# A two-sequence hybrid encoder layer on one core: low-rank blocks in four batches between half units of q and k, and one compressed-projection unit of 416 columns

## The chip, the core and the metric

The kernel runs on one core of a Trainium2 chip (trn2). Five engines take part: TensorE (PE) multiplies into PSUM, VectorE (DVE) and ScalarE (ACT) work on vectors, SyncE (SP) issues most loads, and ScalarE's own queue issues the stores of intermediate results. GpSimd does next to nothing. The metric is the device time of one execution, in microseconds.

## What is computed

One encoder layer is applied to two sequences of 1024 tokens with 1024 features. The changed part is the input phase: the normalised input is projected to q, k and v of mixer A and to two compressed vectors and a rotary key of mixer B, which low-rank weights then expand. Cut to what matters:

```python
hn = rmsnorm(x, g_attn)
proj = hn @ w_in
qa, ka, va, c_q, c_kv, k_rope = jnp.split(proj, splits, axis=-1)
qa = rope(qa.reshape(b, s, N_HEADS_A, HEAD_DIM_A))
ka = rope(ka.reshape(b, s, N_HEADS_A, HEAD_DIM_A))
o_a = dilated_attention(qa, ka, va).reshape(b, s, WIDTH_A)
qb = (rmsnorm(c_q, g_q_lora) @ w_uq).reshape(b, s, N_HEADS_B, QK_NOPE_DIM + QK_ROPE_DIM)
kv = (rmsnorm(c_kv, g_kv_lora) @ w_ukv).reshape(b, s, N_HEADS_B, QK_NOPE_DIM + V_HEAD_DIM)
...
mix = jnp.concatenate([rmsnorm(o_a, g_out_a), rmsnorm(o_b, g_out_b)], axis=-1) @ w_o
x = x + mix
u = depthwise_conv(rmsnorm(x, g_ffn) @ w_up, w_conv, b_conv)
gate, val = u[..., :D_FF], u[..., D_FF:]
x = x + (jax.nn.silu(gate) * val) @ w_down
```

## The kernel before

Each float32 operand is split into a high part (a cast on ScalarE, names ending in `_hi`) and a low remainder (a subtraction on VectorE, `_lo`), and each product is made of three matmuls: high by high, high by low, low by high. The two sequences run one after the other; in each, four phases follow: input projections, attention, output projection, MLP. Each engine runs its own program in the order written, and semaphores tie them together; no scheduler is involved.

The input phase has these stages.

- **Compressed projection** (`unit`, lines 457 to 496). Eight tiles of 128 tokens. TensorE transposes the next tile of x (L455), multiplies the tile by 256 columns of weights (`wc_hi[0]`, 24 matmuls) and then by 160 (`wc_hi[1]`, 24 more), and transposes the normalised c of the tile before (L475). ScalarE copies the products to `cr` (L836, L838) and takes their squares; VectorE normalises `cr`, rotates the rotary key, then makes the low half of the next x tile (`act_lo`, L1123) and normalises the tile after it (`xnorm`, L1117). At tile 5 ScalarE and VectorE also split the weights `w_uq` (L848, L1191), at tile 6 `w_ukv`.
- **Low-rank blocks** (`lora_block`, lines 500 to 533). Thirty blocks of 512 columns, fifteen for each half of the tokens: two rotary query blocks of 6 matmuls, four query blocks of 6, four key blocks of 3, the transposed rotary keys (L529), and four value blocks of 3. Block i lies in PSUM bank (i + 4) mod 6. ScalarE writes its high half to one of six SBUF slots (`block_hi`, L890, `values_hi`, L896), VectorE the low half (`block_lo`, L1203 and L1205, `values_lo`, L1211), and ScalarE's queue stores the slot to HBM two blocks later (`write_out`, L876, L878). A block may start when the low half of the block five before it is in its slot (`in_slot`). The two rotary blocks go through a rotary step: four products and two sums on VectorE (`rotary_lo`, L1219 to L1225) before the halves.
- **q and k units** (lines 535 to 545). Four units of 256 columns, each as two half units g of 512 tokens with 48 matmuls, in two alternating pairs of PSUM banks; each half unit ends in a rotary step. Between those steps ScalarE and VectorE split the weights of coming units (`w_split`, L800 and L1143), which SyncE loads one at a time into a single staging buffer `wst`: a load waits for the split before it.
- **v unit** (lines 546 to 554). Eight tiles of 512 columns, 24 matmuls each, whose weights come from the last two splits.

## Time and profile before

| | |
|---|---|
| median of 3 runs | 3009.16 us (3008.61 to 3016.85) |
| the profiled execution, its own time | 3008.88 us |
| its span, first to last instruction | 3007.1 us |
| TensorE (PE) busy | 2925.0 us, 97% |
| TensorE's share of the chain of waits | 90% |
| weight loads (PEld) busy, beside the matmuls | 2542.7 us, 85% |
| VectorE busy | 1767.5 us, 59% |
| ScalarE busy | 1237.3 us, 41% |
| mean granted clock of TensorE | 0.994 |

Busy time of TensorE is a sum over pipelined matmuls; how fast it goes is read from the distance between the starts of successive ones. A wait is read from the idle time in brackets at the end of a timeline row, with the instruction that ended it. The input phase of the first sequence lasts from the start to about 249 us; that of the second begins at about 1500 us.

### The profile page before, as it was taken

The page shows a single profiled execution, that of the slowest core. Times are in us where ns is not written, and L with a number is a line of the kernel's source. Part 1 is how long each engine was busy: PE and PEld are TensorE (multiplying, and loading weights), DVE is VectorE, ACT ScalarE, POOL GpSimd, SP SyncE. Part 2 cuts the span into 40 slices and gives each one's busy share as a digit, 9 for nine tenths or more (in the row PEclk, how much of TensorE's full clock was granted, in tenths as well). Part 3 has the DMA queues.
Part 4 walks back from the last instruction along what each step waited for, and adds up shares of the span by engine and source line. Part 5 has one row for each costly group of instructions (what it writes and reads, how often), then busy time and mean ns, then how long its engine had stood idle before and what let it go on. Part 6 is the DMA issues. An engine that isn't in the chain of part 4 may idle for free.

```text
span 3007.1 us, 45161 instructions
## 1 busy us (share of the span) xinstructions
PE 2925.0 (97%) x16368; PEld 2542.7 (85%) x16368; DVE 1767.5 (59%) x2376; ACT 1237.3 (41%) x2037; POOL 0.2 (0%) x4
## 2 busy tenths in 40 slices
PE   8899999999999999999988999999999999999998
PEld 7688999989888888888786889999898888888887
DVE  5656887773545444444566468877735544444456
ACT  5315776672422122222353167766724212222223
POOL 0000000000000000000000000000000000000000
PEclk9999999999999999999999999999999999999999
DMA  4766324211111111112138653243112111111112
GB/s 153 256 194 161 84 57 123 64 52 36 57 49 56 49 42 48 45 46 70 63 130 274 182 155 91 70 103 73 43 36 60 48 61 42 42 49 49 49 63 77
DMA packets 221017, 255.94 MB, mean 85 GB/s; under 512 B 21984, under 2 KB 171360, under 8 KB 220896
## 3 DMA queue, kind: packets, MB, share of 16 engines
q1 hardware_dynamic: 167712, 199.28, 23.5%
q10 hardware_dynamic: 53184, 55.06, 5.4%
q8 instruction: 74, 1.21, 0.2%
q14 instruction: 47, 0.39, 0.0%
HBM read 190.86 MB, written 63.44 MB: 85 GB/s over the span
## 4 chain that ended last, share of the span: by engine, by line
PE 90%; DVE 3%; ACT 3%; issue 2%; ACTq 1%; DMA 1%; DVEq 0%; SPq 0%
PE pair L450 72%; PE pair L618 7%; PE pair L594 4%; PE pair L596 4%; PE pair L606 2%; PE pair L455 1%; DMA wst<-in_w_in 1%; ACTq L878 1%; DVE x L1432 0%; ACT junk L775 0%; ACT at_hi L784 0%; ACT slot L890 0%; DVEq L240 0%; DVE wv_lo L1143 0%; DVE at_lo L1123 0%
## 5 line engine op out<-in xcount | busy, mean ns | idle before, releaser
L450 PE MATMUL pair<-at_hi,wu_hi 128*128 128x512 f32 x1408 | 549.6, 390 | 5.7 <-DVE at_lo L1123 5.2
L450 PE MATMUL pair<-at_lo,wu_hi 128*128 128x512 f32 x1408 | 549.0, 390 | 0.0
L450 PE MATMUL pair<-at_hi,wu_lo 128*128 128x512 f32 x1408 | 548.8, 390 | 0.0
L1287 DVE TENSOR_TENSOR pt_lo<-pair,pt_hi 128x512 fp32r<-128x512 f32 x512 | 329.9, 686 | 157.0 <-ACT pt_hi L945 156.7
L945 ACT CAST pt_hi<-pair 128x512 fp32r<-128x512 f32 x512 | 275.7, 590 | 165.9 <-PE pair L618 157.9
L450 PEld LDWEIGHTS pair<-at_hi,wu_hi 128*128 128x128 f32 x1408 | 265.0, 188 | 61.9 <-DVE at_lo L1123 5.7
L1432 DVE TENSOR_TENSOR x<-pair,x 128x1024 f32<-128x1024 f32 x176 | 215.1, 1223 | 167.2 <-PE pair L450 167.2
L450 PEld LDWEIGHTS pair<-at_hi,wu_lo 128*128 128x128 f32 x1408 | 265.0, 188 | 55.5
L450 PEld LDWEIGHTS pair<-at_lo,wu_hi 128*128 128x128 f32 x1408 | 265.0, 188 | 54.8
L935 ACT ACTIVATE prob<-pair,mx 128x1024 f32<-128x1024 f32 x256 | 289.5, 1131 | 0.4 <-issue 0.4
L450 PE MATMUL pair<-wd_hi,h_hi 128*128 128x512 f32 x704 | 274.3, 390 | 1.2 <-DVE x L1432 1.2
L450 PE MATMUL pair<-wd_lo,h_hi 128*128 128x512 f32 x704 | 274.1, 389 | 0.0
L450 PE MATMUL pair<-wd_hi,h_lo 128*128 128x512 f32 x704 | 274.0, 389 | 0.0
L618 PE MATMUL pair<-idn,prob 128*128 128x128 f32 x2048 | 266.9, 273 | 0.9 <-DVE pt_lo L1287 0.9
L1395 DVE SCALAR_TENSOR_TENSOR cv<-pair,cw,cv 128x1023 f32<-128x1023 f32 x42 | 53.9, 1282 | 316.4 <-ACT cv L1037 316.4
L618 PEld LDWEIGHTS pair<-idn,prob 128*128 128x128 f32 x2048 | 229.3, 140 | 5.1 <-DVE pt_lo L1287 4.9
L450 PE MATMUL pair<-kb,qb 96*128 96x512 f32 x768 | 208.1, 406 | 0.8 <-ACT prob L935 0.8
L1003 ACT CAST wd_hi<-ust 128x1024 fp32r<-128x1024 f32 x44 | 44.3, 1053 | 339.8 <-PE pair L450 335.4
L1037 ACT ACTIVATE cv<-pair,cw 128x1024 f32<-128x1024 f32 x42 | 50.8, 1208 | 297.0 <-PE pair L450 297.0
L1266 DVE CUSTOM_DVE_ANT_0 pair<-pair,logc 128x1024 f32<-128x1024 f32 x128 | 156.5, 1224 | 4.7 <-PE pair L450 4.7
L450 PEld LDWEIGHTS pair<-wd_hi,h_hi 128*128 128x128 f32 x704 | 132.1, 188 | 31.8 <-DVE x L1432 2.1
L1269 DVE TENSOR_REDUCE mx<-pair 128x1 f32<-128x1024 f32 x128 | 156.0, 1219 | 0.0
(161 smaller groups left out, 5343.3 us busy)
## 6 DMA issues: line engine op xcount, KB each, us to landing
ust<-in_w_up SPq DMA_DIRECT2D x88, 512.0 KB, 3.8
ust<-in_w_down SPq DMA_DIRECT2D x44, 512.0 KB, 4.1
k<-d_ka SPq DMA_DIRECT2D x64, 256.0 KB, 5.4
wst<-in_w_in SPq DMA_DIRECT2D x15, 1024.0 KB, 5.7
xt<-in_x_seqs SPq DMA_DIRECT2D x18, 512.0 KB, 3.7
d_qn<-slot ACTq DMA_DIRECT2D x16, 512.0 KB, 5.6
d_kn<-slot ACTq DMA_DIRECT2D x16, 512.0 KB, 5.7
d_vb<-slot ACTq DMA_DIRECT2D x16, 512.0 KB, 5.4
```

What stands on the lines that cost most here:

```text
L450: mm = pe.matmul(dst, lhs, rhs, start=(i == 0), stop=(i == n - 1))
L594: pe.matmul(bank(6)[:, 0:2 * P], v2[e][:, k, :], pt_hi[g % 2][:, k, :], start=(k == 0), stop=False)
L596: mm = pe.matmul(bank(6)[:, 0:2 * P], v2[e][:, k, :], pt_lo[g % 2][:, k, :], start=False, stop=(k == NT - 1))
L606: mm = pe.matmul(bank(7)[:, i * HA:(i + 1) * HA], ot[:, i * P:(i + 1) * P], stk[:], start=True, stop=True)
L618: tr = pe.transpose(bank(4 + hb)[:, k * P:(k + 1) * P], prob[t % 2][:, c:c + P], idn[:])
L935: act.activation(prob[t % 2][:], pair[t % 2][:], ACT.Exp, bias=mx[:, t % 4:t % 4 + 1], scale=-1.0, accum_out=den[:, e, t:t + 1]).then_inc( ...
L945: act.copy(pt_hi[t // 2 % 2][:, 4 * hb:4 * hb + 4, t % 2 * P:(t % 2 + 1) * P], bank(4 + hb).rearrange("p (k n) -> p k n", k=4)).then_inc(s ...
L1266: dve.tensor_tensor_reduce(sc, sc, logc[:, u0:u0 + S], 1.0, 3e38, ALU.add, ALU.min, m).then_inc(s_max, 1)
L1269: dve.tensor_reduce(m, sc, AXX, ALU.min).then_inc(s_max, 1)
L1287: dve.tensor_tensor(pt_lo[t // 2 % 2][dst], bank(4 + hb).rearrange("p (k n) -> p k n", k=4), pt_hi[t // 2 % 2][dst].bitcast(F32), ALU.subt ...
L1395: dve.scalar_tensor_tensor(buf[:, 1:S], u[:, 0:S - 1], cw[b][:, 0:1], buf[:, 1:S], ALU.mult, ALU.add).then_inc(s_c0, 1)
L1432: dve.tensor_tensor(x1[:, t, :], pair[2 + t % 2][:], x1[:, t, :], ALU.add).then_inc(s_ya, 1)
```

## The change

The two compressed-projection units become one of 416 columns for tiles 1 to 7: `wc_hi` and `wc_lo` are each one buffer, a tile takes 24 matmuls into one bank, and ScalarE evicts it with one copy. Tile 0 still runs 256 and then 160 columns.

The thirty low-rank blocks are renumbered (query, key, rotary query, rotary key, value within each half of the tokens) and cut into four batches of 7, 8, 8 and 7 (`BATCH`), and q/k half unit b follows batch b on all three engines. Half units 4 to 7 follow as before. The blocks use banks 0 to 3 alone, so a block waits for the low half of the block four before it; `low_at` and `qk_at` give the place of a block and of a half unit in the common order of slots. The weight splits move: the first q unit's behind block 1, the second's behind the rotary step of half unit 0, the third's in front of that of half unit 3, the fourth's behind it. The arithmetic stays the same.

Cut to what matters:

```diff
 U_IN = U_C + U_QK + U_V
 U_O = D // COL
 U_ALL = U_IN + U_O
-MM_SEQ = (U_C + U_O) * NT
+MM_SEQ = (1 + U_O) * NT
...
-C_LAST = 5
+C_LAST = 4
+
+
+
+BATCH = (0, 7, 15, 23, 30)
+
+
+def low_at(n):
+    return n + 2 * sum(n >= b for b in BATCH[1:4])
+
+
+def qk_at(g):
+    return (BATCH[g + 1] if g < 4 else B_BLOCKS) + 2 * g
+
+
+def rope_at(n):
+    return 1 if n < B_HALF else 4
+
+
+def rope_of(g):
+    return (0, 2, 3)[g] if g < 3 else g + 2
...
-        wc_hi = [place(f"wc_hi{i}", [P, NK, COL if i == 0 else KV_COLS], F32R, R_Q + 16 * i) for i in range(2)]
-        wc_lo = [place(f"wc_lo{i}", [P, NK, COL if i == 0 else KV_COLS], F32R, R_Q + 8 + 16 * i) for i in range(2)]
+        wc_hi = place("wc_hi", [P, NK, COL + KV_COLS], F32R, R_Q)
+        wc_lo = place("wc_lo", [P, NK, COL + KV_COLS], F32R, R_Q + 13)
...
                 for t in range(NT):
                     pe.wait_ge(s_alo, s * (3 * NT) + t + 1)
-                    for u in range(U_C):
-
-                        if t + 1 < NT and u == (1 if t == 0 else 0):
-                            pe.wait_ge(s_xn, s * (4 * NT) + t + 2)
-                            transpose_tile(xt[(t + 1) % 2], pair[2])
-                        if t == 0:
+                    if 0 < t < NT - 1:
+                        next_x(t + 1)
+                    if t >= 4:
+                        pe.wait_ge(s_eva, s * NT + t - 3)
+                    if t == 0:
+                        for u, c in enumerate((slice(0, COL), slice(COL, COL + KV_COLS))):
                             pe.wait_ge(s_wlo, s * U_ALL + u + 1)
-                        if t >= 2:
-                            pe.wait_ge(s_eva, s * (U_C * NT) + (t - 2) * U_C + u + 1)
-                        unit(t, wc_hi[u], wc_lo[u], COL if u == 0 else KV_COLS, bank((t * U_C + u) % 4), at_hi, at_lo)
+                            passes = []
+                            for k in range(NK):
+                                tok = slice(0, P)
+                                passes += [(at_hi[:, k, tok], wc_hi[:, k, c]), (at_hi[:, k, tok], wc_lo[:, k, c]),
+                                           (at_lo[:, k, tok], wc_hi[:, k, c])]
+                            mm = product(bank(0)[:, c], passes)
+                            if u == 0:
+                                next_x(1)
+                        mm.then_inc(s_mm, 1)
+                    else:
+                        unit(t, wc_hi, wc_lo, COL + KV_COLS, bank(t % 4), at_hi, at_lo)
                     if t >= 1:
                         c_transposed(t - 1)
...
-                        in_slot(i - SLOTS + 1)
...
-                    product(bank((i + 4) % SLOTS), passes).then_inc(s_blk, 1)
+                    product(bank(n % 4), passes).then_inc(s_blk, 1)
...
+                def low_block(n):
+
+                    hf, m = n // B_HALF, n % B_HALF
+                    tok = slice(hf * HALF, (hf + 1) * HALF)
+                    if n < 4:
+                        pe.wait_ge(s_eva, s * NT + 5 + n)
+                    else:
+                        in_slot(low_at(n - 4) + 1)
...
+                def qk_half(g):
+
+                    u, tok = g // 2, slice(g % 2 * HALF, (g % 2 + 1) * HALF)
+                    pe.wait_ge(s_wlo, s * U_ALL + U_C + u + 1)
+                    if g >= 2:
+                        in_slot(qk_at(g - 2) + 2)
+                    for r in range(2):
+                        ch = slice(r * P, (r + 1) * P)
...
                 pe.wait_ge(s_bwl, s * 2 + 2)
-                for hf in range(2):
-                    i, tok = hf * B_HALF, slice(hf * HALF, (hf + 1) * HALF)
-                    pe.wait_ge(s_clo, s * NT + (4 if hf == 0 else NT))
-                    for r in range(2):
-                        lora_block(i + r, *uq, slice(WA + r * P, WA + (r + 1) * P), tok)
-                    if hf == 0:
-                        pe.wait_ge(s_eva, s * (U_C * NT) + U_C * NT)
-                    for j in range(4):
-                        if hf == 0 and 2 + j == C_LAST:
+                pe.wait_ge(s_clo, s * NT + 4)
+                for b in range(4):
+                    for n in range(BATCH[b], BATCH[b + 1]):
+                        if n == C_LAST:
                             c_transposed(NT - 1)
-                        lora_block(i + 2 + j, *uq, slice(j * P, (j + 1) * P), tok)
...
-                for u in range(U_QK):
-                    pe.wait_ge(s_wlo, s * U_ALL + U_C + u + 1)
-                    for hf in range(2):
-                        g, tok = 2 * u + hf, slice(hf * HALF, (hf + 1) * HALF)
-                        in_slot(B_BLOCKS - 4 if g == 0 else B_BLOCKS if g == 1 else B_BLOCKS + 2 * (g - 1))
-                        for r in range(2):
-                            ch = slice(r * P, (r + 1) * P)
...
+                        low_block(n)
+                    if b == 0:
+                        pe.wait_ge(s_clo, s * NT + NT)
+                    qk_half(b)
+                for g in range(4, 2 * U_QK):
+                    qk_half(g)
                 pe.wait_ge(s_wlo, s * U_ALL + U_IN)
...
-                    act.wait_ge(s_mm, s * (MM_SEQ) + 2 * t + 1)
-                    act.copy(c[:, 0:RQ], bank(2 * t % 4)[:, 0:RQ]).then_inc(s_eva, 1)
-                    act.wait_ge(s_mm, s * (MM_SEQ) + 2 * t + 2)
-                    act.copy(c[:, RQ:RC + ROT], bank((2 * t + 1) % 4)[:, 0:KV_COLS]).then_inc(s_eva, 1)
-                    act.wait_ge(s_eva, s * (U_C * NT) + 2 * t + 2)
+                    act.wait_ge(s_mm, s * (MM_SEQ) + t + 1)
+                    act.copy(c[:], bank(t % 4)[:, 0:RC + ROT]).then_inc(s_eva, 1)
+                    act.wait_ge(s_eva, s * NT + t + 1)
...
-                for hf in range(2):
-                    i, tok = hf * B_HALF, slice(hf * HALF, (hf + 1) * HALF)
-                    rotary_lo(i, hf, bank((i + 4) % SLOTS), bank((i + 5) % SLOTS), cos_tb[:, tok], sin_tb[:, tok], -SCALE_B)
-                    for j in range(8):
-                        block_lo(i + 2 + j, bank((i + 2 + j + 4) % SLOTS), -SCALE_B if j < 4 else 1.0)
-                        if hf == 0 and 2 + j == C_LAST - 1:
+                def low_lo(n):
+
...
+                    if m < 8:
+                        block_lo(low_at(n), bank(n % 4), -SCALE_B if m < 4 else 1.0)
+                    elif m == 8:
+                        rotary_lo(low_at(n), rope_at(n), bank(n % 4), bank((n + 1) % 4), cos_tb[:, tok], sin_tb[:, tok], -SCALE_B)
+                    elif m == 10:
...
+                def qk_lo(g):
+
+                    tok, prod = slice(g % 2 * HALF, (g % 2 + 1) * HALF), pair[2 + g % 2]
+                    rotary_lo(qk_at(g), rope_of(g), prod[:, 0:HALF], prod[:, HALF:2 * HALF], cos_ta[:, tok], sin_ta[:, tok],
...
+                for b in range(4):
+                    for n in range(BATCH[b], BATCH[b + 1]):
+                        low_lo(n)
+                        if n == 1:
+                            w_split(2, wst[:], w_hi[0][:], w_lo[0][:])
+                        if n == C_LAST:
                             c_lo(NT - 1)
-                    block_lo(i + 10, bank((i + 10 + 4) % SLOTS), 1.0, ROT)
-                    for t in range(4):
-                        values_lo(i + 11 + t, bank((i + 11 + t + 4) % SLOTS))
-                    if hf == 0:
-                        w_split(2, wst[:], w_hi[0][:], w_lo[0][:])
-                for g in range(2 * U_QK):
-                    tok = slice(g % 2 * HALF, (g % 2 + 1) * HALF)
-                    prod = pair[2 + (g + 1) % 2]
-                    rotary_lo(B_BLOCKS + 2 * g, 2 + g, prod[:, 0:HALF], prod[:, HALF:2 * HALF], cos_ta[:, tok], sin_ta[:, tok],
-                              -SCALE_A if g // 2 % 2 == 0 else 1.0)
-                    if g < 3:
-                        w_split(3 + g, wst[:], w_hi[1 + g][:], w_lo[1 + g][:])
+                    if b == 3:
+                        w_split(4, wst[:], w_hi[2][:], w_lo[2][:])
+                    qk_lo(b)
+                    if b == 0:
+                        w_split(3, wst[:], w_hi[1][:], w_lo[1][:])
+                w_split(5, wst[:], w_hi[3][:], w_lo[3][:])
+                for g in range(4, 2 * U_QK):
+                    qk_lo(g)
```

ScalarE's part of the new order mirrors VectorE's, which is shown; `write_out` finds the destination of a slot from the new numbering.

On TensorE, in a tile of the compressed projection, before (`wc_hi_65` has 256 columns, `wc_hi_66` 160):

```order
L450 MATMUL pair<-wc_hi_65,at_hi 128x256
L450 MATMUL pair<-wc_lo_67,at_hi 128x256
L450 MATMUL pair<-wc_hi_65,at_lo 128x256
L450 MATMUL pair<-wc_hi_66,at_hi 128x160
L450 MATMUL pair<-wc_lo_68,at_hi 128x160
L450 MATMUL pair<-wc_hi_66,at_lo 128x160
```

and after, from the wait for the tile's low half on:

```order
L506 REGISTER_ALU
L502 REGISTER_ALU [waits act_lo_split]
L475 MATMUL pair<-idn,xt_87 128x128 [waits tile_normalised]
L475 MATMUL pair<-idn,xt_87 128x128 x7
L470 MATMUL pair<-wc_hi,at_hi 128x416
L470 MATMUL pair<-wc_lo,at_hi 128x416
L470 MATMUL pair<-wc_hi,at_lo 128x416
```

One stream of 24 products 416 wide stands where a stream of 24 and a stream of 24 stood.

On TensorE at half unit 0 before, behind the last value block of the second half (`ukv` and `ct` belong to the low-rank blocks, `w_hi_69` and `w_lo_73` to the first q unit):

```order
L450 MATMUL pair<-ukv_lo,ct_hi 128x512
L450 MATMUL pair<-ukv_hi,ct_lo 128x512
L498 REGISTER_ALU
L450 MATMUL pair<-ukv_hi,ct_hi 128x512 [waits block_lo_in_slot]
L450 MATMUL pair<-ukv_lo,ct_hi 128x512
L450 MATMUL pair<-ukv_hi,ct_lo 128x512
L536 REGISTER_ALU
L498 REGISTER_ALU [waits w_lo_split]
L450 MATMUL pair<-at_hi,w_hi_69 128x512 [waits block_lo_in_slot]
L450 MATMUL pair<-at_lo,w_hi_69 128x512
L450 MATMUL pair<-at_hi,w_lo_73 128x512
```

and after, where half unit 0 (now `w_hi_67`, `w_lo_71`) ends:

```order
L470 MATMUL pair<-at_hi,w_lo_71 128x512
L470 MATMUL pair<-at_hi,w_hi_67 128x512
L470 MATMUL pair<-at_lo,w_hi_67 128x512
L470 MATMUL pair<-at_hi,w_lo_71 128x512
L530 REGISTER_ALU
L470 MATMUL pair<-ct_hi,ukv_hi 128x512 [waits block_lo_in_slot]
L470 MATMUL pair<-ct_lo,ukv_hi 128x512
L470 MATMUL pair<-ct_hi,ukv_lo 128x512
L530 REGISTER_ALU
L470 MATMUL pair<-ct_hi,uq_hi 128x512 [waits block_lo_in_slot]
L470 MATMUL pair<-ct_lo,uq_hi 128x512
```

Half unit 0 now stands between two blocks of the first half instead of behind all thirty.

On VectorE, the first blocks behind a weight split: before, value blocks lead into the split of the first q unit (`w_lo_73`) and that into the second rotary step of the blocks (`cos_tb`):

```order
L1211 TENSOR_TENSOR slot_108<-pair,slot_108 128x8x64 [waits block_hi_in_slot]
L1210 REGISTER_ALU
L1211 TENSOR_TENSOR slot_109<-pair,slot_109 128x8x64 [waits block_hi_in_slot]
L1210 REGISTER_ALU
L1211 TENSOR_TENSOR slot_110<-pair,slot_110 128x8x64 [waits block_hi_in_slot]
L1142 REGISTER_ALU
L1143 TENSOR_TENSOR w_lo_73<-wst,w_hi_69 128x2048 [waits w_hi_split]
L1218 REGISTER_ALU [waits block_lo_in_slot]
L1219 TENSOR_TENSOR rp_94<-pair,cos_tb 128x512 [waits block_product_ready]
L1220 TENSOR_TENSOR rp_95<-pair,sin_tb 128x512
```

and after, at the head of batch 1 (`slot_107`, `slot_108` from `rp` are the end of the rotary step of half unit 0, `w_lo_72` the second q/k weights, `slot_109` block 7):

```order
L1261 REGISTER_ALU
L1266 SCALAR_TENSOR_TENSOR slot_107<-rp_92,slot_107 128x512 [waits block_hi_in_slot]
L1266 SCALAR_TENSOR_TENSOR slot_108<-rp_94,slot_108 128x512 [waits block_hi_in_slot]
L1203 REGISTER_ALU
L1204 TENSOR_TENSOR w_lo_72<-wst,w_hi_68 128x2048 [waits w_hi_split]
L1261 REGISTER_ALU
L1264 TENSOR_TENSOR slot_109<-pair,slot_109 128x512 [waits block_hi_in_slot]
L1279 REGISTER_ALU [waits block_lo_in_slot]
L1280 TENSOR_TENSOR rp_92<-pair,cos_tb 128x512 [waits block_product_ready]
L1281 TENSOR_TENSOR rp_93<-pair,sin_tb 128x512
```

The rotary step of a half unit and a weight split now stand ahead of the blocks of batch 1 on this engine.

## Rows read from the trace of the kernel before

**Rows 1.** Windows; columns: length, PE, PEld, DVE, ACT, POOL busy (count), clock, DMA, GB/s
```profile
26.00:71.10 45.10, 45.10 (x398) 45.10 (x397) 28.76 (x72) 28.31 (x78) 0.00 (x0) 1.00 0.43 147
71.10:116.20 45.10, 34.00 (x137) 24.15 (x135) 29.63 (x48) 19.69 (x37) 0.00 (x0) 0.92 0.81 279
116.20:159.80 43.60, 43.60 (x192) 36.11 (x193) 24.95 (x31) 11.42 (x13) 0.00 (x0) 1.00 0.59 190
...
1569.40:1614.10 44.70, 33.94 (x135) 24.11 (x133) 29.63 (x48) 19.65 (x37) 0.00 (x0) 0.92 0.81 280
```

**Rows 2.** Timeline of TensorE, one compressed-projection tile: start, us, line, tiles, count
```profile
38.32 0.50 PE L475 MATMUL pair<-idn,cr 128*128 128x128 f32 x3
38.65 1.04 PE L455 MATMUL pair<-idn,xt 128*128 128x128 f32 x8
39.45 0.36 PE L450 MATMUL pair<-wc_hi,at_hi 128*128 128x256 f32 x1
39.65 0.28 PE L450 MATMUL pair<-wc_lo,at_hi 128*128 128x256 f32 x1
...
42.40 0.24 PE L450 MATMUL pair<-wc_hi,at_hi 128*128 128x160 f32 x1
...
45.04 0.50 PE L475 MATMUL pair<-idn,cr 128*128 128x128 f32 x3
```

**Rows 3.** Timeline of ScalarE (first line) and VectorE beside those tiles
```profile
38.52 0.29 ACT L838 COPY cr<-pair 128x160 f32<-128x160 f32 x1 [2.17 <-PE pair L450]
...
40.19 0.17 DVE L1182 RECIPROCAL rs<-sd 128x2 f32<-128x2 f32 x1 [2.28 <-ACT sd L778]
...
42.03 1.22 DVE L1123 TENSOR_TENSOR at_lo<-pair,at_hi 128x1024 fp32r<-128x1024 f32 x1
...
43.35 1.28 DVE L1117 SCALAR_TENSOR_TENSOR xt<-xt,rs,gin 128x1024 f32<-128x1024 f32 x1
...
60.38 0.17 DVE L1182 RECIPROCAL rs<-sd 128x2 f32<-128x2 f32 x1 [2.28 <-ACT sd L778]
...
63.89 1.22 DVE L1123 TENSOR_TENSOR at_lo<-pair,at_hi 128x1024 fp32r<-128x1024 f32 x1
```

**Rows 4.** Timeline of TensorE, low-rank blocks and the first half unit
```profile
104.10 0.80 PE L450 MATMUL pair<-ct_hi,ukv_hi 128*128 128x512 f32 x1 [6.12 <-DVE slot L1205]
...
116.17 0.50 PE L450 MATMUL pair<-at_hi,w_hi 128*128 128x512 f32 x1 [1.54 <-DVE slot L1203]
116.51 0.39 PE L450 MATMUL pair<-at_lo,w_hi 128*128 128x512 f32 x1
...
127.19 0.39 PE L450 MATMUL pair<-at_hi,w_hi 128*128 128x512 f32 x1
```

**Rows 5.** Timeline of ScalarE (first line) and VectorE: weight split, rotary, blocks
```profile
95.30 1.91 ACT L800 CAST w_hi<-wst 128x2048 fp32r<-128x2048 f32 x1
...
99.46 0.68 DVE L1219 TENSOR_TENSOR rp<-pair,cos_tb 128x512 f32<-128x512 f32 x1
...
103.36 1.29 DVE L1205 SCALAR_TENSOR_TENSOR slot<-rp,slot 128x512 fp32r<-128x512 f32 x2
105.28 1.41 DVE L1205 SCALAR_TENSOR_TENSOR slot<-pair,slot 128x512 fp32r<-128x512 f32 x2 [0.63 <-ACT slot L890]
...
127.39 0.69 DVE L1219 TENSOR_TENSOR rp<-pair,cos_ta 128x512 f32<-128x512 f32 x1 [6.18 <-PE pair L450]
...
133.70 2.29 DVE L1143 TENSOR_TENSOR w_lo<-wst,w_hi 128x2048 fp32r<-128x2048 f32 x1 [1.10 <-ACT w_hi L800]
```

**Rows 6.** Windows around the longest idle time of TensorE; columns as in rows 1
```profile
101.50:104.00 2.50, 0.00 (x0) 0.00 (x0) 2.37 (x5) 1.23 (x2) 0.00 (x0) 0.50 1.03 345
104.00:108.00 4.00, 3.90 (x9) 3.13 (x10) 2.73 (x5) 1.93 (x4) 0.00 (x0) 0.50 1.09 379
108.00:110.00 2.00, 2.00 (x11) 1.31 (x10) 0.69 (x1) 1.01 (x2) 0.00 (x0) 0.95 1.05 391
```

**Rows 7.** Chain of waits in order of time: start, us, what; the value units
```profile
204.32 43.85 PE pair L450 x192
```

More of the change, by code:

```diff
@@ new lines, in qk_half @@
+                def qk_half(g):
[5 more added lines that the diff above has]
+                        ch = slice(r * P, (r + 1) * P)
+                        passes = []
+                        for k in range(NK):
+                            passes += [(w_hi[u][:, k, ch], at_hi[:, k, tok]), (w_hi[u][:, k, ch], at_lo[:, k, tok]),
+                                       (w_lo[u][:, k, ch], at_hi[:, k, tok])]
+                        product(pair[2 + g % 2][:, r * HALF:(r + 1) * HALF], passes).then_inc(s_blk, 1)
@@ new lines, in write_out @@
+                def write_out(i):
+                    if i >= V0:
+                        write_values(i, d_va, i - V0)
+                        return
+                    for n in range(B_BLOCKS):
+                        if low_at(n) == i:
+                            hf, m = n // B_HALF, n % B_HALF
+                            tok = slice(hf * HALF, (hf + 1) * HALF)
+                            if m < 8:
+                                write_block(i, (d_qn if m < 4 else d_kn)[:, m % 4 * P:(m % 4 + 1) * P, tok])
+                            elif m < 10:
+                                write_block(i, d_qr[:, m - 8, :, tok])
+                            elif m == 10:
+                                write_block(i, d_kr[:, :, tok], ROT)
+                            else:
+                                write_values(i, d_vb, 4 * hf + m - 11)
+                            return
+                    for g in range(2 * U_QK):
+                        if i - qk_at(g) in (0, 1):
+                            ch, tok = slice(g // 4 * P, (g // 4 + 1) * P), slice(g % 2 * HALF, (g % 2 + 1) * HALF)
+                            write_block(i, (d_qa, d_ka)[g // 2 % 2][:, i - qk_at(g), ch, tok])
@@ L1249, in _ @@
+                w_split(5, wst[:], w_hi[3][:], w_lo[3][:])
+                for g in range(4, 2 * U_QK):
+                    qk_lo(g)
                     if g in (5, 6):
-                        if g == 5:
-                            dve.wait_ge(s_blk, s * BLOCKS + B_BLOCKS + 12)
                         c = slice((g - 5) * COL, (g - 4) * COL)
```

138 lines of the change are left out of this document (67 added, 71 removed).

## The prediction

> **What bounds the kernel now.** I read the page first: TensorE is busy for 97% of the span and makes up 90% of the chain of waits, so only work taken from TensorE, or idle time of TensorE, can move the end. The change touches the input phase alone, which both sequences go through. Cut into stretches [rows 1], that phase has TensorE full while the compressed projections run (26.0 to 71.1), busy for 34.0 of 45.1 us in the low-rank blocks (71.1 to 116.2, clock 0.92), and full again in the first four half units. The second sequence repeats it (33.9 of 44.7). So two sums are wanted for each sequence: what the wide unit takes off a full TensorE, and whether the new order shortens or lengthens the stretch from the last compressed product to the end of half unit 3. That stretch lasts 45.1 + 43.6 = 88.7 us now. Behind it nothing changes: half units 4 to 7 need only the one before last, and the start of the value units at 204.32 [rows 7] hangs on half unit 5, whose rotary step releases the last weight split and load. The later phases run the same instructions.
>
> **The wide unit.** Products follow each other every (42.40 - 39.65) / 23 = 0.120 us at 256 columns [rows 2] and every (127.19 - 116.51) / 47 = 0.227 us at 512 [rows 4]; on the line between them 416 columns take 0.187 us. A tile now is 0.33 (three transposes of c) + 0.80 (eight of x) + 5.59 for 48 products [rows 2]. With 24 wide ones the last term is 24 x 0.187 + 0.08 (the longer first step) = 4.56, a saving of 1.03 us on each of the 7 tiles that change; tile 0 keeps its two products because the second weights land later. At most that is 7.2 us. At least it is 0.4, if 416 columns cost what 512 do (24 x 0.227 + 0.08 = 5.53); a loss is excluded, since wider products than these are in the trace.
> The other engines are hidden now by 0.74 us a tile only (x is ready at 43.35 + 1.28 = 44.63 [rows 3], its transposes start one tile after 38.65, at 45.37), so their loop has to be followed. From the end of a unit (38.32) ScalarE's copy starts at 38.52, VectorE's reciprocal at 40.19, and the tile after next is normalised at 44.63, so that its transposes can start 6.36 us after that unit [rows 2, 3]. Nothing on VectorE in that piece is idle. The copy grows from 160 to 416 columns; I take 0.2 more (an estimate; in proportion to 0.29 us it would be 0.46, at least 0). The loop is 6.56 + 0.80 + 4.56 = 11.92 us for two tiles, above TensorE's own 11.38. So unit 1 ends at 26.00 + 4.56 = 30.56, unit 3 at 42.48, unit 5 at 54.40, and unit 6 after its own 5.69 at 60.09. Unit 7 waits for its low half, which comes 4.73 us after the reciprocal because the split of the query weights is in between (60.38 to 65.11 [rows 3]): 54.40 + 0.2 + 0.2 + 1.67 + 4.73 = 61.2, so it ends near 65.8 instead of 71.1. **5.3 us saved** per sequence.
> The Trainium skill (TensorE: Matmul & The Clock Gate, "Back-to-back issue gap") gives columns / 2.4 GHz + 2.5 ns between warm products, 109 ns at 256 and 216 ns at 512. The trace has 120 and 227, so the measurement decides. By the page a wide product would take 176 ns, the loop 11.7 us, and the saving would be some 0.9 us larger.
>
> **The new order, batch by batch.** Terms: six products of 512 for a query block (1.36 us), three for a key block (0.68), the same with a longer first step for a value block (0.34 from 116.17 to 116.51, so 0.8), half of the eight x transposes for the four of the keys (0.4), 48 x 0.227 = 10.9 for a half unit [rows 2, 4]. A block may start once the low half of the block four before it is in its slot. A rotary pair has its first low half done 3.90 + 0.65 = 4.55 us after VectorE starts it, the second 0.65 later, and the next ordinary block's low half starts 1.92 after the first one's [rows 5]. After a half unit VectorE's rotary step starts 0.20 us later (127.39 against 127.19) and the weight split behind it ends 8.80 later (133.70 + 2.29) [rows 4, 5].
> Batch 0. After the last compressed product the copy, statistics and normalising of tile 7 keep VectorE for 0.2 + 0.2 + 1.67 + 1.84 (40.19 to 42.03, where the next step starts [rows 3]) = 3.9 us. Two blocks later comes the split of the first q weights, which ScalarE can end at 5.7 (after c's high half, two blocks and 1.91 [rows 5]) and VectorE at 8.1. Three more blocks and c's last low half, at 0.6 each with one handshake with ScalarE of 0.6 (the 0.63 in front of 105.28 [rows 5]), make 11.1. Half unit 0 waits for that, though its own 7 blocks are done by 9.3; it ends at **22.0**.
> Batch 1. VectorE now has the rotary step and the weight split of half unit 0 ahead of the first block, so that block's low half is done 8.80 + 0.6 = 9.4 us after the half unit. TensorE has only four blocks that need no newer slot: 0.68 + 2 x 1.36 + 0.4 = 3.8 us of work. It stands for 5.6 us, runs one block, and stands again until the rotary pair's first low half at 9.3 + 4.6 = 13.9. The last value block needs the transposed keys' low half (13.2 + 1.92 + 0.7 = 15.9), so half unit 1 starts at 16.7 after half unit 0, against 6.9 us of work: 22.0 + 16.7 + 10.9 = **49.6**.
> Batch 2. The rotary step, then a first low half at 0.20 + 3.9 + 1.92 + 0.7 = 6.7; four query blocks (5.5) nearly cover it. Three more handshakes at about 1 us each bring half unit 2 to 10.5 after half unit 1, ending at **71.0**.
> Batch 3. Two rotary steps follow each other: 5.4 + 4.5 = 9.9 until the fifth block may start, with 3.9 us of cover, so TensorE stands for 6 us; the last block is released at 11.9 and half unit 3 starts at 12.7, ending at **94.6**.
> That is 5.9 more than 88.7. The idle time has not gone; it sits at the head of batches 1 and 3, where a rotary step and a weight split that used to lie beside half units are queued ahead of the blocks. The weight loads are no term: the third q/k unit lands long before its split, and the fourth has all of half units 4 and 5.
>
> **The clock.** Idle for 6.12 us, TensorE was granted 0.5 (1.2 GHz) from 101.5 to 104 and on to 108 while it multiplied again, and 0.95 after that [rows 4, 6]: some 4 us at half speed. The waits of 5.6 and 6 us are alike, so I expect the same twice a sequence. In batch 1 the last three blocks then take 1.28 us each from 13.9 on, and half unit 1 starts at 17.8, with the clock back after 4 us of work, about there. Batch 3 likewise starts at 13.8. With 0.3 for the rest, **2.5 us**; nothing if the clock holds, 6.6 if it returns only 4 us into each half unit (2 x 2.05 more).
>
> **Sum.** Per sequence -5.3 + 5.9 + 2.5 = +3.1, for both +6.2. The profiled execution took 3008.88 us (span 3007.1), 0.3 below the median of 3009.16, so the sums are made against 3008.88: **3015 us**.
>
> **Rivals.** (1) The halves hide the waits, as interleaving them suggests: the blocks' 28.9 us of TensorE work and four half units make 72.5 instead of 88.7, the time 3008.9 - 2 x (16.2 + 5.3) = 2966. For it speaks the 11 us of idle TensorE in each sequence [rows 1]; against it, that VectorE's order puts the rotary step first in every batch but 0. (2) Slower: the clock comes back late, 4 us into half units 1 and 3. Price 2 x 4.1: 3023. It decides as soon as the few products between the two waits of a batch do not count toward the return. The two restarts differ from the single one in rows 6 by just this broken start. The Trainium skill (same page, "What's actually happening") says that the gate watches activity on a free-running schedule, so the return need not keep a fixed distance from a restart; the single return in rows 6 cannot show that. (3) The clock never falls, since the waits are broken by a block: 3010. (4) The wide products cost as much as 512 columns, saving 0.4: 3009 + 2 x 8.0 = 3025. That the change does not reorder what it says is excluded by the order of the instructions.
>
> **How the numbers follow.** Forecast 0.45, rival 1 0.08, rival 2 0.22, rival 3 0.19, rival 4 0.06. A measurement of this kernel tells 0.3% (9 us) from no change: the bounds are 3000 and 3018. Faster: rival 1 and a sliver of rival 3, 0.10. Slower: rivals 2 and 4 and 0.05 of the forecast's upper side, 0.33. Same: 0.57. The range reaches from a saving of 7.2 with a clock that holds (2 x -1.3, and some 4 for handshakes shorter than I took) to rival 4: 3002 to 3025, leaving out rival 1 and the outer ends.
>
> **What would show it.** Right: the stretch from tile 1's first wide product to the last lasts near 40 us instead of 45; TensorE shows two waits of 5 to 6 us per sequence on the low half of a slot, in front of the first value block after half unit 0 and in front of the second after half unit 2; the clock reads 0.5 behind them; half unit 3 ends 95 to 97 us after the compressed projections. Wrong: TensorE's idle time in those batches below 8 us together, no clock loss, or a tile cadence off 5.7 to 6.0 us.

## The result, and the profile after

The changed kernel takes 3022.05 us (median; 3020.3 to 3023.9) where the kernel before takes 3012.9 (3008.5 to 3017.2) beside it: a ratio of 1.0032, 95% interval 1.0024 to 1.0041. One of its twelve executions took 5926.85 us, a slow one; it is left out of the range and of the ratio. The forecast of 3015 lies 7 us below, inside its range of 3002 to 3025. The profiled executions, 3021.48 (span 3019.7) and 3008.88, are 12.6 us apart, more than the medians, since the profile of before is from the low end of its runs. Accounts against the traces below go by the 12.6.

TensorE's stretches in the first sequence, answering to [rows 1] and [rows 6]; columns as there. 26.0 to 65.9 is the compressed stage, 77.0 the start of half unit 0, and then batch and half unit alternate, roughly, to the end of half unit 3 at 165.6:

```profile
26.00:65.90 39.90, 38.69 (x227) 37.09 (x226) 28.70 (x72) 27.38 (x71) 0.00 (x0) 1.00 0.47 166
65.90:77.00 11.10, 8.63 (x41) 6.51 (x39) 7.83 (x16) 7.49 (x16) 0.00 (x0) 0.99 0.41 131
77.00:88.60 11.60, 11.60 (x45) 9.43 (x45) 1.15 (x2) 0.60 (x1) 0.00 (x0) 0.86 0.67 238
88.60:106.30 17.70, 9.18 (x33) 6.74 (x32) 14.37 (x20) 6.07 (x9) 0.00 (x0) 0.74 0.61 213
106.30:118.00 11.70, 11.70 (x50) 9.57 (x50) 2.07 (x3) 1.61 (x3) 0.00 (x0) 0.95 0.63 184
118.00:129.90 11.90, 10.12 (x42) 7.39 (x42) 8.53 (x13) 4.38 (x8) 0.00 (x0) 1.00 0.59 208
129.90:140.80 10.90, 10.90 (x50) 9.03 (x49) 2.49 (x4) 1.67 (x3) 0.00 (x0) 1.00 0.69 254
140.80:153.70 12.90, 6.74 (x25) 5.06 (x25) 11.51 (x19) 4.25 (x7) 0.00 (x0) 0.79 0.51 190
153.70:165.60 11.90, 11.90 (x51) 9.73 (x50) 4.04 (x4) 2.98 (x3) 0.00 (x0) 0.94 0.82 247
```

The compressed stage ends 5.2 us earlier (65.9 for 71.1). The stretch from there to the end of half unit 3 lasts 99.8 us where it lasted 88.7. TensorE's idle time there is now mainly in two places, batch 1 (17.7 us, 9.2 busy) and batch 3 (12.9 us, 6.7 busy), and VectorE is the busier engine in both. Beside half units 0, 1 and 2 VectorE is busy for only 1 to 2.5 of 11 us (4 of 12 beside half unit 3): work and room stand in different places.

TensorE's waits in that stretch (start, duration, in brackets the idle time before and what ended it), answering to [rows 4]:

```profile
74.53 0.50 PE L470 MATMUL pair<-ct_hi,ukv_hi 128*128 128x512 f32 x1 [0.97 <-DVE slot L1266]
76.99 0.79 PE L470 MATMUL pair<-at_hi,w_hi 128*128 128x512 f32 x1 [1.50 <-DVE ct_lo L1228]
77.58 0.63 PE L470 MATMUL pair<-at_lo,w_hi 128*128 128x512 f32 x1
...
98.95 0.80 PE L470 MATMUL pair<-ukv_hi,ct_hi 128*128 128x512 f32 x1 [5.45 <-DVE slot L1264]
103.67 0.80 PE L470 MATMUL pair<-ukv_hi,ct_hi 128*128 128x512 f32 x1 [3.07 <-DVE slot L1266]
...
150.36 0.79 PE L470 MATMUL pair<-ukv_hi,ct_hi 128*128 128x512 f32 x1 [6.16 <-DVE slot L1266]
```

The granted clock (the last number but two of a row) at the start of half unit 0 and behind the two longest waits:

```profile
77.00:79.70 2.70, 2.70 (x6) 2.14 (x7) 1.15 (x2) 0.60 (x1) 0.00 (x0) 0.50 1.00 291
98.90:100.40 1.50, 1.45 (x3) 0.84 (x3) 1.38 (x3) 0.00 (x0) 0.00 (x0) 0.50 0.41 79
150.30:154.90 4.60, 4.54 (x11) 3.57 (x12) 2.88 (x6) 2.35 (x5) 0.00 (x0) 0.50 1.01 353
```

The waits of 5.45 and 6.16 us are the two that were forecast, and the 3.07 is the second stop that was forecast for batch 1. The low clock at 76.99 was not forecast: half unit 0 begins at a clock of 0.50 (1.2 GHz), and its first products start 0.43 us apart instead of 0.23. VectorE in front of the 5.45 (the first five rows), and in front of the 6.16:

```profile
89.70 0.69 DVE L1280 TENSOR_TENSOR rp<-pair,cos_ta 128x512 f32<-128x512 f32 x1 [11.32 <-PE pair L470]
...
93.61 1.29 DVE L1266 SCALAR_TENSOR_TENSOR slot<-rp,slot 128x512 fp32r<-128x512 f32 x2
96.00 2.29 DVE L1204 TENSOR_TENSOR w_lo<-wst,w_hi 128x2048 fp32r<-128x2048 f32 x1 [1.10 <-ACT w_hi L845]
98.21 0.68 DVE L1264 TENSOR_TENSOR slot<-pair,slot 128x512 fp32r<-128x512 f32 x1
99.02 0.69 DVE L1280 TENSOR_TENSOR rp<-pair,cos_tb 128x512 f32<-128x512 f32 x1
...
140.38 0.69 DVE L1280 TENSOR_TENSOR rp<-pair,cos_ta 128x512 f32<-128x512 f32 x1 [6.69 <-PE pair L470]
...
145.71 0.69 DVE L1280 TENSOR_TENSOR rp<-pair,cos_tb 128x512 f32<-128x512 f32 x1
...
149.61 1.41 DVE L1266 SCALAR_TENSOR_TENSOR slot<-rp,slot 128x512 fp32r<-128x512 f32 x2
```

At 89.70 VectorE has been idle for 11.32 us, nearly all of half unit 0. Then the rotary step (`cos_ta`) and the weight split go ahead of the first block, whose low half at 98.21 releases TensorE; at 140.38 the half unit's rotary step goes ahead of the blocks' own (`cos_tb`).

The value units start at 209.58 for 204.32 [rows 7], 5.3 us later; in the second sequence, counted from its first x transposes, 7.1 us later. That is 12.4 of the 12.6; the phases behind are alike.

### The profile page after: what moved, and what is told of

The parts are those of the page before. It is cut to its first block, busy times and chain, and to the rows that moved or that the text cites. A ratio compares the mean times of both kernels' runs of the same rounds, so it can differ in the third digit from the quotient of the medians.

```text
span 3019.7 us, 44433 instructions
## 1 busy us (share of the span) xinstructions
PE 2920.3 (97%) x16032; PEld 2534.4 (84%) x16032; DVE 1767.1 (59%) x2376; ACT 1234.3 (41%) x2021; POOL 0.2 (0%) x4
## 4 chain that ended last, share of the span: by engine, by line
PE 89%; DVE 4%; issue 3%; ACT 3%; DMA 1%; DVEq 0%; ACTq 0%; SPq 0%
PE pair L470 71%; PE pair L663 7%; PE pair L639 4%; PE pair L641 4%; PE pair L651 2%; DMA wst<-in_w_in 1%; PE pair L475 1%; ACT junk L820 1%; DVE at_lo L1184 0%; DVE x L1505 0%; ACT at_hi L829 0%; DVE slot L1266 0%; DVEq L260 0%; DVE wv_lo L1204 0%; DVE rp L1281 0%
```

## Experiments

My theory: the wide unit gives what the two-tile loop allows; the batches lose because VectorE's rotary steps and a weight split stand ahead of the blocks; a half clock behind each wait makes it worse. Rivals are named with each run. Ratios are to the kernel before on the same chip, whose median there was 3012.9 to 3014.4 us; differences from the changed kernel are differences of medians.

**One part alone.** The first two runs take the change apart. In the first, the kernel before gets the wide unit and nothing else:

```diff
-        wc_hi = [place(f"wc_hi{i}", [P, NK, COL if i == 0 else KV_COLS], F32R, R_Q + 16 * i) for i in range(2)]
+        wc_hi = place("wc_hi", [P, NK, COL + KV_COLS], F32R, R_Q)
...
-                        unit(t, wc_hi[u], wc_lo[u], COL if u == 0 else KV_COLS, bank((t * U_C + u) % 4), at_hi, at_lo)
+                        unit(t, wc_hi, wc_lo, COL + KV_COLS, bank(t % 4), at_hi, at_lo)
...
-                        pe.wait_ge(s_eva, s * (U_C * NT) + U_C * NT)
+                        pe.wait_ge(s_eva, s * NT + NT)
```

> The kernel before with the 416-column unit alone, the thirty blocks in their old order. My account: the stage of compressed projections ends 5.2 us earlier in each sequence (last compressed product at 65.9 us instead of 71.1 in the first), the stretch from there to the end of half unit 3 keeps its 88.7 us, so 10.5 us less in all: 3002 us where the kernel before takes 3013, a ratio of 0.9965. Rival: the blocks behind are paced by VectorE's chain, which is no shorter, and give the saving back as longer waits on the low halves: a stretch of about 94 us and a ratio of 1.000.

Measured: 3003.6 us against 3013.5, ratio 0.9968 (0.9956 to 0.9980). The old blocks, from the last compressed product at 67.0 to half unit 0 (first row), and the first 2.2 us of half unit 0 in the second sequence (second row):

```profile
67.00:112.00 45.00, 34.74 (x137) 24.80 (x135) 29.63 (x48) 19.89 (x37) 0.00 (x0) 0.92 0.80 277
...
1607.80:1610.00 2.20, 2.20 (x6) 1.79 (x7) 0.98 (x2) 1.11 (x2) 0.00 (x0) 0.59 1.04 383
```

The stage ended at 67.0 and not at 65.9 as expected, because tile 1 began at 26.8 instead of 26.0; from there on it lasted as long as in the changed kernel (40.3 us). The blocks keep their 45 us [rows 1]. The saving is kept; the rival that VectorE takes it back falls. The second row was in no account: after a wait of only 1.70 us the clock read 0.59, where the same place in the first sequence, after 1.71 us, and in the kernel before read 1.00.

In the second run the four batches stay and the two narrow units come back:

```diff
-                        unit(t, wc_hi, wc_lo, COL + KV_COLS, bank(t % 4), at_hi, at_lo)
+                        unit(t, wc_hi[u], wc_lo[u], COL if u == 0 else KV_COLS, bank((t * U_C + u) % 4), at_hi, at_lo)
...
-                        pe.wait_ge(s_eva, s * NT + 5 + n)
+                        pe.wait_ge(s_eva, s * (U_C * NT) + 13 + n)
```

> The changed kernel with the two compressed units of 256 and 160 columns put back; the four batches stay. My account: the parts add up. The compressed stage ends at 71.1 again, and the stretch from there to the end of half unit 3 stays at 99.8 us as in the changed kernel, against 88.7 before: 11 us a sequence above the kernel before, 3034 to 3035 us, a ratio of 1.007, with three stretches of clock 0.5 in each sequence. Rival: the first drop of the clock (at half unit 0) comes only because the short compressed stage leaves VectorE late; with the old stage it is absent, and the stretch is 98 us, the ratio 1.006 or less. Second rival: the wide unit is worth nothing, and the ratio is 1.003 as with it.

Measured: 3029.7 us, ratio 1.0055 (1.0041 to 1.0069). The start of half unit 0 in the first sequence, and in the second:

```profile
82.79 0.49 PE L470 MATMUL pair<-at_hi,w_hi 128*128 128x512 f32 x1 [1.50 <-DVE ct_lo L1218]
...
1591.29 0.79 PE L470 MATMUL pair<-at_hi,w_hi 128*128 128x512 f32 x1 [1.49 <-DVE ct_lo L1218]
```

```profile
82.80:85.00 2.20, 2.20 (x10) 1.82 (x11) 1.15 (x2) 0.60 (x1) 0.00 (x0) 1.00 1.02 311
...
1591.30:1594.00 2.70, 2.70 (x6) 2.13 (x7) 1.15 (x2) 0.60 (x1) 0.00 (x0) 0.50 1.02 321
```

This is 5 us less than the 3034 to 3035 expected; the profiled execution, at 3033.8, was the slowest of the five. The batches cost 16 us and the wide unit brings 10, so the parts add up to within the spread of the runs (16.2 - 9.9 = 6.3 against 9.1 measured for both); that the wide unit is worth nothing falls. The ratio alone would also fit the first rival (1.006 or less); the traces decide. On the drop at half unit 0 neither theory was right: after the same two waits, to 0.01 us, it came in one sequence and not in the other. It does not hang on the length of the compressed stage.

**What TensorE waits for.** The second q/k split goes from behind the rotary step of half unit 0 to behind batch 1's blocks (VectorE's part is shown, ScalarE's is alike):

```diff
+                    if b == 1:
+                        w_split(3, wst[:], w_hi[1][:], w_lo[1][:])
                     if b == 3:
                         w_split(4, wst[:], w_hi[2][:], w_lo[2][:])
                     qk_lo(b)
-                    if b == 0:
-                        w_split(3, wst[:], w_hi[1][:], w_lo[1][:])
```

> The changed kernel with the split of the second q/k weights moved from behind the rotary step of half unit 0 to behind the blocks of batch 1, on ScalarE and VectorE; nothing else moves. My account: TensorE's 5.45 us wait in front of the fifth block of batch 1 is VectorE's rotary step and this split queued ahead of the first block, so it falls by the split and its handshake (3.0 us) to about 2.4 us; half unit 1 starts 15 us after half unit 0 instead of 18.1; 6 us less for both sequences, 3016 us, ratio 1.0012; up to 3 us a sequence more if the clock then holds at 1.00. Rival: what releases the block is the store of an older slot or ScalarE, not VectorE's queue; then the wait stays above 5 us or comes back in front of the rotary pair's successors, and the ratio stays at 1.003.

Measured: 3016.3 us, ratio 1.0008 (0.9999 to 1.0017), 5.7 less than the changed kernel. TensorE's two waits in batch 1:

```profile
96.85 0.50 PE L470 MATMUL pair<-ukv_hi,ct_hi 128*128 128x512 f32 x1 [2.78 <-DVE slot L1264]
101.57 0.79 PE L470 MATMUL pair<-ukv_hi,ct_hi 128*128 128x512 f32 x1 [3.76 <-DVE slot L1266]
```

The first wait falls from 5.45 to 2.78, where 2.4 was expected, and half unit 1 starts 2.7 us earlier. So this wait is the work queued ahead of the block, not a store. ScalarE's part of the split moved too, so the run does not separate the two engines; in the trace VectorE's low half is what ends the wait. The three products behind the 2.78 ran at the full clock (0.50 us for the first), but behind the second wait, 3.76, the clock was half again (0.79).

**The clock.** Extra products fill TensorE's waits, 65 in each sequence; they are added work, and nothing reads their results (`fill` issues as many products of 512 columns as its second argument says):

```diff
+                        fill(pair[3 if b else 2], {6: 3, 11: 21, 12: 12, 27: 24}.get(n, 0))
                         low_block(n)
                     if b == 0:
+                        fill(pair[2], 5)
                         pe.wait_ge(s_clo, s * NT + NT)
```

> The changed kernel with 65 extra products of 512 columns in each sequence, in the places where TensorE stands: 3 and 5 in batch 0, 21 in front of the fifth block of batch 1, 12 two blocks on, 24 in front of the fifth block of batch 3; their results go to the banks that the next half unit overwrites. They are as long as the waits (0.227 us each), so by themselves they cost at most some 0.5 us a sequence. My account: a clock of 0.5 behind the waits costs 4.2 us a sequence (1.6 in half unit 0, about 1.5 behind each of the other two); with TensorE kept busy the granted clock stays at 1.00, half unit 0 lasts 10.9 us instead of 12.5, and the time falls by about 8 us to 3014, a ratio of 1.0005. Rival: what runs at the low clock is paced by VectorE anyway, so that the products go faster and the waits grow: the same time as the changed kernel, 3022, ratio 1.003, or longer by the filler's own cost.

Measured: 3016.4 us, ratio 1.0008 (0.9999 to 1.0017), 5.7 less than the changed kernel, with more work in it. Half unit 0, batch 1, and batch 3:

```profile
77.60:88.50 10.90, 10.90 (x48) 9.04 (x49) 1.16 (x2) 0.60 (x1) 0.00 (x0) 1.00 0.71 255
88.50:106.20 17.70, 15.69 (x69) 11.94 (x68) 14.69 (x21) 6.52 (x9) 0.00 (x0) 1.00 0.65 231
...
139.00:152.00 13.00, 12.06 (x54) 9.18 (x53) 11.60 (x19) 4.52 (x8) 0.00 (x0) 1.00 0.53 196
```

In the whole input phase the granted clock stays at 1.00. The value units start 3.5 us sooner behind the compressed stage in the first sequence, 4.7 in the second, 8.2 in all, as expected. Half unit 0 lasts 10.9 instead of 12.5 as said; batches 1 and 3, which VectorE paces in part, gain 1.1 and 1.3 us. Of the 8.2 the medians show 5.7, where 8 were expected; in the trace some 2 us are lost in the attention phases, whose work is the same. There the clock falls once in each sequence, to 0.51 and 0.50 (at 255.5 and 1757.4 us, for 3.4 us each), while the changed kernel's trace reads 1.00 in both places.

**A version that follows the theory.** If VectorE's order is the cause, the rotary step of half unit b belongs beside half unit b + 1, that is behind the blocks of batch b + 1, on ScalarE and VectorE (VectorE's part is shown; the slots are renumbered to fit):

```diff
                     if b == 3:
                         w_split(4, wst[:], w_hi[2][:], w_lo[2][:])
-                    qk_lo(b)
-                    if b == 0:
+                    if b >= 1:
+                        qk_lo(b - 1)
+                    if b == 1:
                         w_split(3, wst[:], w_hi[1][:], w_lo[1][:])
+                qk_lo(3)
```

> The changed kernel with the rotary step of half unit b placed behind the blocks of batch b + 1 on ScalarE and VectorE (for the first three half units), the second q/k split behind the first of these; TensorE's order stays, the slots are renumbered to fit. My account: TensorE's waits at the head of batches 1 and 3 come from the rotary step and split queued ahead of the blocks on VectorE. With those beside the next half unit, batch 1 lasts about 10.8 us instead of 18.1 (left: the wait for the blocks' own rotary pair, some 3.6 us), batch 2 8.5 instead of 10.8, batch 3 10.6 instead of 14.2; 13.6 us less a sequence, 2995 us, ratio 0.994, up to 5 us more if the clock falls behind the waits that remain. Rival: VectorE and ScalarE have no room for the step beside a half unit either (blocks' handshakes, stores of older slots), the wait only moves to the next batch, and the time is within 6 us of the changed kernel, ratio 1.001 to 1.003.

Measured: 2998.8 us, ratio 0.9955 (0.9941 to 0.9970). TensorE's waits in batches 1 and 3, and VectorE in front of the first:

```profile
98.12 0.80 PE L480 MATMUL pair<-ukv_hi,ct_hi 128*128 128x512 f32 x1 [3.55 <-DVE slot L1278]
...
139.19 0.80 PE L480 MATMUL pair<-ukv_hi,ct_hi 128*128 128x512 f32 x1 [3.55 <-DVE slot L1278]
```

```profile
91.38 0.69 DVE L1276 TENSOR_TENSOR slot<-pair,slot 128x512 fp32r<-128x512 f32 x1 [12.75 <-ACT slot L949]
93.48 0.69 DVE L1292 TENSOR_TENSOR rp<-pair,cos_tb 128x512 f32<-128x512 f32 x1 [1.41 <-PE pair L480]
...
97.38 1.34 DVE L1278 SCALAR_TENSOR_TENSOR slot<-rp,slot 128x512 fp32r<-128x512 f32 x2
...
103.84 0.69 DVE L1292 TENSOR_TENSOR rp<-pair,cos_ta 128x512 f32<-128x512 f32 x1
```

Batches 1 to 3 last 11.8, 8.2 and 11.1 us (10.8, 8.5 and 10.6 expected); the half unit's rotary step (`cos_ta`) now stands at 103.84, behind the blocks. 23 us are gone of the 27 expected, the clock apart: the theory of VectorE's order holds, and VectorE has the room; the rival that the wait only moves on falls. What remains is the blocks' own rotary pair (`cos_tb`), 3.55 us twice a sequence, with a clock of 0.50 behind it.

The next run also puts that pair at the end of its batch (VectorE's part is shown; TensorE, ScalarE and the stores follow it):

```diff
-                    elif m == 8:
-                        rotary_lo(low_at(n), rope_at(n), bank(n % 4), bank((n + 1) % 4), cos_tb[:, tok], sin_tb[:, tok], -SCALE_B)
-                    elif m == 10:
+                    elif m == 13:
+                        rotary_lo(low_at(n), rope_at(n), bank(n % 4), bank((n + 1) % 4), cos_tb[:, tok], sin_tb[:, tok], -SCALE_B)
+                    elif m == 8:
                         block_lo(low_at(n), bank(n % 4), 1.0, ROT)
-                    elif m > 10:
+                    elif m < 13:
                         values_lo(low_at(n), bank(n % 4))
```

> As the run with the rotary steps one batch later, and besides the two rotary query blocks go to the end of batches 1 and 3 (the key and value blocks of the half come ahead of them), so that their rotary step too lies beside a half unit. My account: batches 1 and 3 last about 7 us each, batch 2 about 9 (VectorE carries 3 us of rotary work over into it): the stretch from the compressed projections to the end of half unit 3 is about 79 us against 99.8 in the changed kernel and 88.7 before; some 20 us less a sequence than the changed kernel, 2981 us, ratio 0.990. Rival: with nothing queued wrongly, the blocks' handshakes between ScalarE and VectorE are the bound, about 1 us a block; the stretch stays at 84 to 86 us, 2992 us, ratio 0.993, no better than the run with the rotary pairs in place.

Measured: 2989.3 us, ratio 0.9925 (0.9910 to 0.9939). Batch 1 (first row), the wait that is left in the first sequence, and the first 2 us of half unit 0 in either sequence:

```profile
89.00:97.00 8.00, 7.87 (x37) 6.11 (x36) 4.65 (x8) 3.51 (x6) 0.00 (x0) 1.00 0.75 242
```

```profile
145.99 0.50 PE L480 MATMUL pair<-at_hi,w_hi 128*128 128x512 f32 x1 [2.93 <-DVE slot L1276]
```

```profile
78.20:80.00 1.80, 1.80 (x8) 1.52 (x9) 1.13 (x2) 0.60 (x1) 0.00 (x0) 1.00 1.00 280
...
1564.00:1566.00 2.00, 2.00 (x5) 1.61 (x6) 1.14 (x2) 0.60 (x1) 0.00 (x0) 0.50 1.00 271
```

The stretch to the end of half unit 3 lasts 76 us, better than the 79 expected, without a clock drop in batches 1 to 3; the rival that the handshakes bound it at 84 to 86 falls. The change also took two of the six PSUM banks from the blocks; they are not the cause of the waits, for this version has the same four banks, and TensorE shows no wait in its batches 1 to 3. Yet the whole gains 33 us on the changed kernel and not 41: half unit 4 now waits 2.93 us in each sequence for the rotary step of half unit 2, which stands behind the pair's and a split on VectorE. In the first sequence the clock falls behind that wait, to 0.50 from 148 to 150 us; in the second it reads 1.00 behind the same wait. That is a new wait that I had not worked out. (The split cannot go ahead of batch 3's last blocks: its buffer shares memory with the low-rank weights that they still use.) Some 3 us more are lost in the phases behind, most of it in the second sequence, where the clock falls to 0.5 at 2133.9 and 2144.2 us for 3.4 us each and the changed kernel's trace reads 1.00. Half unit 0 shows again that the same wait, 1.50 us, is followed by a drop in one sequence and none in the other; there the half unit lasts 12.6 and 11.0 us.

**The short wait.** Half unit 0 does not read the compressed vectors that it waited for:

```diff
+                    qk_half(b)
                     if b == 0:
                         pe.wait_ge(s_clo, s * NT + NT)
-                    qk_half(b)
```

> The changed kernel with TensorE's wait for the last low half of the compressed vectors moved from in front of half unit 0 to behind it (the half unit does not read them). It stood 1.50 us there, behind a wait of 0.97 two blocks earlier, and the clock read 0.5 over the first 3 to 4 us of half unit 0 in both sequences. My account: half unit 0 starts 1.5 us earlier, 9.6 us after the compressed projections; if the two short waits in a row let the clock fall, it now holds and half unit 0 lasts 10.9 us; but batch 1 is paced by VectorE's rotary step behind half unit 0, so the whole gain of 3.1 us a sequence is kept: 3016 us, ratio 1.001. Rival: the drop at half unit 0 does not hang on the second wait (in the run with the batches alone the same two waits were followed by it in one sequence and not in the other); it comes anyway, and only 1.5 us a sequence are gained: 3019 us, ratio 1.002.

> The run with the rotary steps one batch later and the rotary pairs last, with the same wait moved behind half unit 0. My account: 1.5 us a sequence less by the wait, and the 3 us of half clock that the second sequence showed there less as well: 2989 - 3 to 6 = 2983 to 2986 us, ratio 0.991. Rival: half unit 0 starts earlier, and VectorE, which still has batch 0's last low halves to make, holds batch 1 by as much more: 2989 us, ratio 0.9925.

Measured: 3015.8 us (ratio 1.0008, 0.9999 to 1.0017) for the changed kernel with this alone, 6.3 less; and 2983.1 us (ratio 0.9892, 0.9876 to 0.9908) on top of the run before, 6.2 less. Half unit 0 and the wait that follows it, in the first of them, and batches 1 to 3 with half units 1 and 2 between them in the second:

```profile
75.90:79.00 3.10, 3.10 (x15) 2.58 (x14) 2.44 (x4) 1.76 (x4) 0.00 (x0) 1.00 0.95 254
```

```profile
96.17 0.80 PE L470 MATMUL pair<-ukv_hi,ct_hi 128*128 128x512 f32 x1 [5.45 <-DVE slot L1264]
```

```profile
87.60:130.40 42.80, 42.67 (x192) 34.87 (x191) 30.33 (x44) 16.74 (x26) 0.00 (x0) 1.00 0.85 291
```

Half unit 0 starts 1.7 us earlier behind the compressed stage, and the clock holds in all four sequences of the two runs, against 8 drops in the 10 sequences profiled with the wait in place (changed kernel, batches alone, split moved, rotary later, pair last). Batch 1 begins earlier by all of it: the 5.45 is the same wait, shifted. The rivals, that the drop comes anyway or that VectorE holds batch 1, fall. The last version beats both kernels; in it TensorE is nearly full through batches 1 to 3.

## Why the prediction was right or wrong, point by point

Right in kind: no gain, some loss, and by the mechanisms named. Of the 7 us between 3015 and 3022, 4 lie in the starting point: the sum was made from an execution of 3008.88, and the median of twelve beside the changed kernel was 3012.9. The other 3 lie in the sum. The forecast's own steps beside the traces (first sequence, us; the third column is the run with the waits filled, where the clock never falls):

| step | forecast | changed kernel | waits filled |
|---|---|---|---|
| compressed stage, saving | 5.3 | 5.2 | |
| half unit 0 starts after it | 11.1 | 11.13 | 11.12 |
| half unit 0 lasts | 10.9 | 12.5 | 10.9 |
| half unit 1 starts behind it | 16.7, 17.8 with the clock | 18.1 | 17.0 |
| half unit 2 starts behind that | 10.5 | 10.8 | 10.8 |
| half unit 3 starts behind that | 12.7, 13.8 with the clock | 14.2 | 12.9 |
| whole stretch | 94.6, 97.1 with the clock | 99.8 | 95.5 |

- **The wide unit** was right by its mechanism, the loop over two tiles, and in size to half a microsecond; that the stage ended within 0.1 us of the forecast is luck. Tile 1 began at 25.59 us for 26.00 before, which is not of the change's making (26.80 in the run with the wide unit alone). From tile 1's first product on, the stage lasts 40.3 us for 45.1 in either sequence: 4.8 saved, 5.3 forecast. Products follow each other every 0.190 us (37.92 to 42.10 below, 22 steps) where 0.187 was taken; tile pairs take 12.07 us (36.80 to 48.87) for 11.92. TensorE stands for 0.34 us at every second tile; that it stands there is the loop's doing, though its terms gave 0.54 (11.92 - 11.38):

```profile
25.59 0.43 PE L470 MATMUL pair<-wc_hi,at_hi 128*128 128x416 f32 x1
...
36.80 1.09 PE L475 MATMUL pair<-idn,xt 128*128 128x128 f32 x8 [0.34 <-DVE xt L1178]
...
37.92 0.35 PE L470 MATMUL pair<-wc_lo,at_hi 128*128 128x416 f32 x1
...
42.10 0.35 PE L470 MATMUL pair<-wc_hi,at_lo 128*128 128x416 f32 x1
...
48.87 1.09 PE L475 MATMUL pair<-idn,xt 128*128 128x128 f32 x8 [0.34 <-DVE xt L1178]
...
61.20 0.45 PE L470 MATMUL pair<-wc_hi,at_hi 128*128 128x416 f32 x1 [0.52 <-DVE at_lo L1184]
```

  The rival of products as dear as 512 columns falls. So does the 0.176 us that the Trainium skill's formula gave (TensorE: Matmul & The Clock Gate, "Back-to-back issue gap"). In the second sequence the saving is only 4.5 us (from the first x transposes to the last compressed product 62.8 before, 58.3 after): there tile 1 starts 0.3 us later behind those transposes, which I had not looked at.
- **The new order** was right: both waits at the places and of the size forecast (5.6 and 6, measured 5.45 and 6.16), and the filled run, free of the clock, has batches 1 to 3 of 17.0, 10.8 and 12.9 for 16.7, 10.5 and 12.7. The runs with the split moved and the rotary steps moved show the cause, not just its fit.
- **The clock** is the term that was mis-sized: 2.5 us a sequence forecast, 3.5 and 4.7 measured by the filled run. The step that failed is "I expect the same twice a sequence": there were three drops. I had worked out the wait in front of half unit 0 (blocks done at 9.3, released at 11.1), but took a drop only from a wait as long as that of [rows 6]. The third costs 1.6 us. Rival 2 had the loss to the clock above the forecast, by another way: the clock came back within 1 us of where it was forecast in batches 1 and 3, and fell once more.
- **The rest of the difference.** Forecast +6.2; the traces show +12.4 at the value units. The sequences give 5.3 and 7.1 for 3.1 each: 1.6 each is the third drop, 0.8 the smaller saving in the second sequence, and the remaining 2 us are tenths in batches 1 to 3 and the rest of the clock's loss. Against the medians (+9.1) the miss is about half of this.
- **Its own signs.** The 40 us of the wide stage, the two long waits and the half clock behind them came as listed. Two signs were missed by little: half unit 3 ends 99.8 us after the compressed projections (95 to 97 listed), for the reasons above, and a tile takes 6.04 us (5.7 to 6.0 listed).
- **Rival 1**, that half units hide the waits, decided nothing here, but was not wrong in principle: with VectorE's order changed and the short wait moved, the same interleaving gives 2983 us. It failed by that order, as was said against it. **Rival 3** fell with the first row of half clock.

## What to carry to other kernels

When blocks of two kinds are interleaved on the bound engine, write down for each helper engine what stands ahead of the first block of each batch: the post-processing of one piece has to lie beside the next piece, one batch later, or interleaving only moves the wait. Look in the trace for the opposite sign of the same thing, a helper that is idle for the whole of a long piece (11.32 us here) and late right behind it. And drop a wait in front of work that does not need its data, even one of 1.5 us, since it can cost as much again in the clock.

## What the runs showed of the hardware

A wait of 1.50 us, 1 us of work behind one of 0.97, was followed by a half clock of some 3 to 6 us in 8 of 10 sequences and not in the other two, though the waits were alike to 0.01 us and, in two kernels, both cases fell into one execution. One of 1.70 us in the kernel with the wide unit alone behaved so too, and so did one of 2.93 us in front of half unit 4, in each of the last two versions with the rotary pair last. So the clock after a short wait is not a function of that wait. The Trainium skill (TensorE: Matmul & The Clock Gate, "What's actually happening") says that the gate watches on a free-running schedule. The trace agrees with this: like waits were followed by either level.

The spread of the kernel before (3008 to 3018 us for the same program) goes with the clock: runs below 3011 us had a mean granted clock of 0.994, those above 3016 us 0.990 or 0.991. Where in those runs the clock fell, no trace shows.
